# A decay step of one head pair moved ahead of another pair's four gated copies in VectorE's queue

**Profiler page.** How to read it: one execution, slowest core, us unless ns; L and a number is a source line. 1 busy time by engine, 2 the same in 40 slices (tenths; PEclk the granted TensorE clock), 3 DMA queues, 4 the chain that set the end, 5 groups by cost and what they waited for, 6 DMA issues and landing times.

```text
span 792.1 us, 11786 instructions
## 1 busy us (share of the span) xinstructions
PE 781.1 (99%) x4394; PEld 665.4 (84%) x4394; DVE 582.3 (74%) x835; ACT 413.5 (52%) x714; POOL 33.0 (4%) x30
## 2 busy tenths in 40 slices
PE   7999999999999999999999999999999999999997
PEld 6888888888888888899899888888888888888886
DVE  6649897987999798832656777655467777779986
ACT  7546666675667566522615544434343333365443
POOL 1560000000000000020000000000000000000000
PEclk9999999999999999999999999999999999999999
DMA  9772121202201211112111001243433333395222
GB/s 330 247 253 54 28 54 53 53 26 53 53 26 46 54 44 43 32 54 62 38 36 27 29 28 54 93 160 120 146 120 107 106 107 107 108 369 214 107 106 107
DMA packets 72483, 76.31 MB, mean 96 GB/s; under 512 B 3804, under 2 KB 57207, under 8 KB 71928
## 3 DMA queue, kind: packets, MB, share of 16 engines
q1 hardware_dynamic: 72242, 75.45, 29.9%
q10 hardware_dynamic: 198, 0.28, 0.1%
HBM read 55.79 MB, written 15.73 MB: 90 GB/s over the span
## 4 chain that ended last, share of the span: by engine, by line
PE 93%; ACT 2%; DVE 2%; issue 1%; DMA 1%; SPq 0%; DVEq 0%; ACTq 0%
PE pj L708 27%; PE pj L833 6%; PE tr L1002 6%; PE ob L951 5%; PE sc L951 5%; PE ob L781 4%; PE ob L1002 4%; PE pj L1002 4%; PE tr L791 4%; PE sc L1002 3%; PE pj L724 3%; PE pj L814 3%; PE sc L757 2%; PE sc L756 2%; PE ob L1028 1%; PE sc L1028 1%
## 5 line engine op out<-in xcount | busy, mean ns | idle before, releaser
L708 PE MATMUL pj<-h_lo,w_hi 128*128 128x512 f32 x336 | 133.2, 396 | 0.0
L708 PE MATMUL pj<-h_hi,w_lo 128*128 128x512 f32 x336 | 132.1, 393 | 0.0
L708 PE MATMUL pj<-h_hi,w_hi 128*128 128x512 f32 x336 | 132.0, 393 | 0.0
L1691 DVE TENSOR_TENSOR_SCAN surv<-surv,diag 128x128 f32<-128x128 f32 (+3 forms) x64 | 86.4, 1349 | 7.5 <-ACT surv L1182 7.3
L708 PEld LDWEIGHTS pj<-h_hi,w_hi 128*128 128x128 f32 x336 | 63.1, 188 | 12.6
L708 PEld LDWEIGHTS pj<-h_hi,w_lo 128*128 128x128 f32 x336 | 63.2, 188 | 12.4 <-issue 0.3
L708 PEld LDWEIGHTS pj<-h_lo,w_hi 128*128 128x128 f32 x336 | 63.1, 188 | 12.3 <-issue 0.2
L1228 ACT ACTIVATE wt_hi<-tr 128x512 fp32r<-128x512 f32 (+2 forms) x96 | 43.6, 490 | 36.4 <-PE tr L791 35.0
L1628 DVE TENSOR_TENSOR w_lo<-w_raw,w_hi 128x1024 fp32r<-128x1024 f32 x33 | 40.3, 1221 | 23.0 <-ACT w_hi L1124 22.8
L1726 DVE TENSOR_TENSOR wt_lo<-tr,wt_hi 128x512 fp32r<-128x512 f32 (+2 forms) x96 | 50.2, 550 | 7.1 <-ACT wt_hi L1228 6.6
L1695 DVE TENSOR_TENSOR beta<-beta,surv 128x128 f32<-128x128 f32 (+3 forms) x64 | 48.6, 759 | 6.5
(11 more groups left out here) (435 smaller groups left out, 1895.7 us busy)
## 6 DMA issues: line engine op xcount, KB each, us to landing
w_raw<-in_w_in SPq DMA_DIRECT2D x30, 512.0 KB, 3.9
y_scratch<-y_ring SPq DMA_DIRECT2D x28, 256.0 KB, 2.0
graw<-in_w_in SPq DMA_DIRECT2D x14, 512.0 KB, 5.2
y_back<-y_scratch SPq DMA_DIRECT2D x14, 512.0 KB, 5.2
x_t<-in_x SPq DMA_DIRECT2D x8, 512.0 KB, 6.8
wrow<-in_w_out SPq DMA_DIRECT2D x4, 1024.0 KB, 9.0
w_scratch<-wsum SPq DMA_DIRECT2D x4, 1024.0 KB, 5.0
wout_raw<-in_w_out SPq DMA_DIRECT2D x8, 512.0 KB, 8.8
```

Source lines behind the costliest of these rows:

```text
L708: mm = pe.matmul(pj[bank][:, :], (w_lo if p == 2 else w_hi)[:, slot, k, :], (h_lo if p == 1 else h_hi)[:, k, HALF * h:HALF * h + HALF], st ...
L1691: dve.tensor_tensor_scan(s[:, ::-1], s[:, ::-1], d[:, ::-1], 0.0, ALU.mult, ALU.add)\
```

**Old kernel.**

| | before |
|---|---|
| time, median of 3 (lowest to highest) | 793.86 us (793.69 to 794.44) |
| profiled execution: time, span | 793.86 us, 792.1 us |
| TensorE matmul (PE) busy | 781.1 us, 99% |
| VectorE (DVE) busy | 582.3 us, 74% |
| ScalarE (ACT) busy | 413.5 us, 52% |
| TensorE in the chain that ended last | 93% |
| TensorE's waits for other engines, all before 15 us | 2.9 + 1.6 + 0.3 + 0.3 us |
| mean granted clock of TensorE | 0.998 |

**Computes.**

```python
proj = jnp.einsum('bsd,dn->bsn', h, w_in)                       # z columns among them
log_alpha = log_sigmoid(alpha_logit) / GLA_GATE_TEMP            # per channel and token
cum = lax.cumsum(log_alpha, axis=3)                             # within chunks of 64 tokens
q_dec = q * jnp.exp(cum) * scale
k_inv = k * jnp.exp(-cum)
k_to_end = k * jnp.exp(cum_last - cum)
...
o_gla = _rmsnorm(o_intra + o_inter, g_gla_norm)
y_gla = (o_gla * jax.nn.silu(gla_z)) @ w_o_gla
```

**Patch.** In tile `z2`, the event `log1 1` moves from ahead of matmul 13 (behind the four `out` events) to ahead of matmul 0 (before them).

```diff
-        + mix("z2", [(("out", 0, 0), 1), (("out", 0, 1), 4), (("out", 0, 2), 8), (("out", 0, 3), 12), (("log1", 1), 13),
+        + mix("z2", [(("log1", 1), 0), (("out", 0, 0), 1), (("out", 0, 1), 4), (("out", 0, 2), 8), (("out", 0, 3), 12),
                      (("log2", 1), 25)])
```

**Predicted.** The prediction took TensorE, busy 99% of the span, to bound the kernel. To 793.86 us it added 7.0 of stall and 2.0 for the lower clock, giving 802.9 us, range 800.7 to 804.8.

**Outcome.** Run time went up by 1.1%.

The changed kernel takes 802.58 us (median of 5, 801.08 to 803.26) against 793.86 us of the kernel before in the same runs: ratio 1.0106, 95% interval 1.0092 to 1.0121, so 8.7 us slower.

What follows compares the result with a forecast made beforehand.

Steps and rivals of the forecast that it cites:

- Nothing to win for the moved operations: VectorE: the subtraction waits for ScalarE's logarithm and starts at 433.54 us in either order; nothing is won.
- A stall of 7.0 us at the third turn: TensorE stands still from about 430.8 to 437.8 us, as its third turn needs the bank the first copy frees.
- The clock: Matmuls after the stall probably run at 1.2 GHz at first; 1 to 3 us of loss, 2 as likely.
- How soon the clock falls: Last matmuls in slice 786 to 787, clock 0.68 in slice 788 to 789; a 7 us stall is longer.
- Nothing gives the stall back: Fourth turn and later users only shift along, since TensorE is the limit to the end.
- The sum: Whole kernel: 793.86 + 7.0 + 2.0 = 802.9 us; chance of slower 0.97.

Runs made afterwards that it cites:

- the second chip: Chip of the last two follow-up runs; there the changed kernel, without edits, took 802.41 us against 792.19 of the kernel before, ratio 1.0128.

**Why the prediction came out, and where a step was off.**

The main cause: moving the subtraction and running sum of pair 1 ahead of pair 0's four copies in VectorE's queue gained nothing, since they wait for ScalarE's logarithm in either place; but the first copy now starts only behind them, and TensorE's third turn, which needs the bank that this copy frees, stands still for 6.88 us in a kernel whose limit is TensorE. The clock that falls in the stall costs another 2.2 to 2.5 us. With VectorE's order left as changed and the third and fourth turn put into two free banks, the kernel took 793.18 us against 793.04 before (95% interval of the ratio 0.9992 to 1.0011): the loss is gone to within the noise.

- **Nothing to win for the moved operations: held.** The prediction took the start of the subtraction from the end of the logarithm. By the rows of before the last copy even ended some 0.2 us behind the logarithm (433.62 against 433.40 us), so at most that could be won. The subtraction started 5.19 us after the first turn in the changed kernel and 5.23 before. VectorE's 4.38 us of idle time in front of it are new, while the first copy's input lay ready. The Trainium skill, page "TensorE: Matmul & The Clock Gate", section "Architectural detail: the array is 16× 32×32, not 1× 128×128", calls the queues of ScalarE and VectorE strict FIFO; the trace agrees with these 4.38 us.
- **A stall of 7.0 us at the third turn: held.** The trace has one wait of 6.88 us there. With the moved operations behind the first copy the wait went to the fourth turn and was 5.51 us; behind the second copy there was none, and the time was that of before (793.04 against 793.04 us). So the dependence is on the bank, two turns back. (TensorE was said to wait for other engines only in the first 15 us; its last wait, of 0.3 us, ends at 26.8 us in the kernel before, which changes nothing at 430.)
- **The clock: the mechanism held, the size was a guess and a little low.** 2 us was put down for it, from a band of 1 to 3, as no row before showed how long it would stay low; that it came so close is in part luck. It stayed at half for 5.1 us of TensorE's work (4.8 on the second chip), and the traces put 2.3 to 2.5 us on it. From the first turn to a later block of products the changed kernel took 148.68 us, and 148.50 on the second chip; the same kernel with 60 idle transposes in the stall, whose clock stayed at 1.00, took 146.20 and 146.19. In time, on the second chip, 802.41 - 800.21 = 2.20 us. The same page of the Trainium skill, section "Terms", puts the penalty at about the throttled time times the share of pulses that is held back. Counted over the 5.1 us in which TensorE worked at half clock, an estimate by it is 2.55 us, and the traces, with 2.3 to 2.5, come close; counted over all 6.8 us at half, 1.7 of them inside the stall, it would be 3.4, which the traces do not bear out.
- **How soon the clock falls: read from the wrong place.** At the end of the kernel before, it fell some 2 us after the last matmul, and the prediction took that delay over. In the changed kernel it fell 5.2 us after the last matmul (429.92 to about 435.1). On the second chip the same kernel showed 4.8 us (430.09 to about 434.9). The conclusion, that a stall of 7 us outlasts the delay, stood, but by 1.7 us and not by 5. With the moved operations behind the first copy the stall was 5.51 us and the clock fell 2.4 us after the last matmul; so the delay of one place did not carry over to another.
- **Nothing gives the stall back: held to some tenths.** From the block that ends the stretch to the last stage the changed kernel is 0.2 us shorter than the kernel before (575.95 to 780.85 against 567.53 to 772.64 us).
- **The sum.** 9.0 us were forecast, and 8.7 measured at first, 10.2 on the second chip, where the kernel before was faster (792.19 us); in the traces 9.3 to 9.5 us were lost between the first turn and that later block. The first traced execution is only 8.2 us longer as a whole, because its first turn came 1.04 us sooner, by start-up waits that differ between executions. Why the kernel before is faster on the second chip is open, as there is no trace of it there.

**What to carry to other kernels.**

Before an operation is moved up in the queue of an engine that works in order, read what it waits for: if that comes no sooner, the move gains nothing and holds back what now stands behind it. Then look at what those held-back operations release; here a copy off the critical path held one of two banks, and the place where the move turned from free to 7.4 us was one list entry (behind the second copy or behind the first). On a kernel bound by TensorE a stall can be dearer than its length: for this one, of 6.88 us, the low clock behind it added a third.

**What the runs showed of the hardware.**

The delay between TensorE's last matmul and the fall of its clock was 1.9 us at the end of the kernel before (786.42 to about 788.4), 2.4 us in the stall of 5.51 us (the moved operations behind the first copy), and 5.2 and (on the second chip) 4.8 us in the stall of 6.88 us. The time at half clock after the restart was 3.7 us (437.14 to about 440.9) for the shorter stall and 5.1 and 4.8 for the longer, so the price was 1.9 us (7.40 lost less 5.51 of wait) and 2.3 to 2.5 us (against the kernel with the stall filled). Counted from its fall, the clock stood at half for 6.8 us in each of the three (434.04 to 440.88; 435.08 to 441.90; 434.92 to 441.74 on the second chip, all read from slices). Of this, 3.1, 1.7 and 2.1 us passed while TensorE stood still anyway, and the more did, the less the low clock cost. Three stalls do not make this a rule. The idle transposes, 60 in 6.71 us, kept the clock up and gave this price back, without touching the stall itself. What decides between the shorter and the longer delay was not tried.
